# A seventh place for expert weights, a written-out first stretch, and a gather moved behind its sweeps

## The diff under test

The places are laid out anew over slots 2, 0 and 1, in that order, and over a larger part of the arena; there are seven. Expert 0's first stretch is written out: its piece j lies in place j + 1, and its loads wait for the ring slots in the order 2, 0, 1, in halves where a place crosses from one slot to the next. The second stretch's first piece goes to place 0 without a wait. From then on piece j lies in place j, and the seventh place is not filled again. On TensorE the first stretch is written out too, the three stretches left of expert 0 are a loop of their own, and experts 1 to 7 a second loop; before it was one loop for all. The gather of expert 1's tokens goes from ahead of the first sweep to behind the fourth, just ahead of the `down` pieces. The bytes loaded and the arithmetic are the same.

```diff
-        pieces = [ring_flat[:, j * GU:(j + 1) * GU] for j in range(4)]
-        pieces += [ring_flat[:, 4 * GU:4 * GU + ET_A * D], arena[:, LATE_AT:LATE_AT + ET_B * D]]
-        N_PIECES = len(pieces)
-        PIECE_SLOTS = [range(a // SLOT, (b - 1) // SLOT + 1) for a, b in
-                       [(j * GU, (j + 1) * GU) for j in range(4)] + [(4 * GU, 4 * GU + ET_A * D)]]
+        in_slot = [ring_flat[:, i * SLOT:(i + 1) * SLOT] for i in range(RING)]
+        late = arena[:, LATE_AT:LATE_AT + 2 * D + GU + ET_B * D]
+        places = [[(0, 4, late[:, 2 * D:2 * D + GU])],
+                  [(0, 4, in_slot[2][:, 0:GU])],
+                  [(0, 2, in_slot[2][:, GU:GU + 2 * EW]), (2, 2, in_slot[0][:, 0:2 * EW])],
+                  [(0, 4, in_slot[0][:, 2 * EW:2 * EW + GU])],
+                  [(0, 4, in_slot[1][:, 0:ET_A * D])],
+                  [(0, 2, in_slot[1][:, ET_A * D:(ET_A + 2) * D]), (2, 2, late[:, 0:2 * D])],
+                  [(0, 3, late[:, 2 * D + GU:])]]
+
+        def run(j, k, width):
+            for first, n, where in places[j]:
+                if first <= k < first + n:
+                    return where[:, (k - first) * width:(k - first + 1) * width]
+        N_PIECES = 6
+        FIRST_AFTER = {(0, 0): 2, (1, 2): 0, (3, 0): 1}
...
-        EX_LOADS = [16] * (N_PIECES - 1) + [32]
+        EX_LOADS = [16, 16, 32, 16, 16, 32]
+        first_loaded = [sem(f"first_stretch_piece_loaded{i}") for i in range(N_PIECES)]
+        FIRST_LOADS = [16, 32, 16, 16, 32, 32]
...
+            def gate_up(j, w, rows, k, n, where, f0, which):
+                sp.dma_start(where[:, 0:n * EW].rearrange("p (k n) -> p k n", n=EW),
+                             w.rearrange("(k p) n -> p k n", p=P)[:, rows + k:rows + k + n, bass.ds(f0, EW)]).then_inc(which[j], 16)
+
+            def down_pair(j, down, row, where, which):
+                sp.dma_start(where, down[bass.ds(row, 2 * P), :].rearrange("(p s) n -> p (s n)", s=2)).then_inc(which[j], 16)
+
+            def first_stretch(gate, up, down):
+                for j, (w, kh) in enumerate(((gate, 0), (up, 0), (gate, 1), (up, 1))):
+                    for k, n, where in places[j + 1]:
+                        if (j, k) in FIRST_AFTER:
+                            slot = FIRST_AFTER[j, k]
+                            sp.wait_ge(released[slot], t.count[f"released{slot}"] + 1)
+                        gate_up(j, w, 4 * kh, k, n, where, 0, first_loaded)
+                down_pair(4, down, 0, places[5][0][2], first_loaded)
+                sp.wait_ge(z_ready, 8 * TT)
+                down_pair(4, down, 2 * P, places[5][1][2], first_loaded)
+                last = places[6][0][2]
+                down_pair(5, down, ET_A * P, last[:, 0:2 * D], first_loaded)
+                sp.dma_start(last[:, 2 * D:3 * D], down[(ET - 1) * P:ET * P, :]).then_inc(first_loaded[5], 16)
+
+            def expert_stretch(gate, up, down, f0, empty=()):
...
+                    if j not in empty:
                         sp.wait_ge(ex_released[j], t.up(f"ex_released{j}"))
                 for j, (w, kh) in enumerate(((gate, 0), (up, 0), (gate, 1), (up, 1))):
                     place(j)
-                    sp.dma_start(pieces[j].rearrange("p (k n) -> p k n", n=EW),
-                                 w.rearrange("(k p) n -> p k n", p=P)[:, 4 * kh:4 * kh + 4, bass.ds(f0, EW)])\
-                      .then_inc(ex_loaded[j], 16)
+                    for k, n, where in places[j]:
+                        gate_up(j, w, 4 * kh, k, n, where, f0, ex_loaded)
...
+                down_pair(5, down, f0 + ET_A * P, places[5][0][2], ex_loaded)
+                sp.dma_start(places[5][1][2][:, 0:D], down[bass.ds(f0 + (ET - 1) * P, P), :]).then_inc(ex_loaded[5], 16)
...
-                        expert_stretch(gate, up, down, 0, True)
-                        done = 1
+                        first_stretch(gate, up, down)
+                        expert_stretch(gate, up, down, EW, empty=(0,))
+                        done = 2
...
+                def piece_loaded(j, first):
+                    if first:
+                        pe.wait_ge(first_loaded[j], FIRST_LOADS[j])
+                    else:
+                        pe.wait_ge(ex_loaded[j], t.up(f"ex_loaded{j}", EX_LOADS[j]))
...
-                pe.wait_ge(dve_to_pe, t.up("dve_to_pe"))
-                gather(2).then_inc(full_act, 1)
-                pe.wait_ge(drained_act, d_act)
-                claim(3)
                 d_dve = t.value("drained_dve")
-                with pe.Fori(0, N_EXP) as e:
-                    adds = {f"ex_loaded{j}": N_ST * EX_LOADS[j] for j in range(N_PIECES)}
-                    adds.update(hid_ready=2 * N_ST, dve_to_pe=1)
-                    t.enter(e, N_EXP, adds)
-                    y_rows_read = e * 4 + d_act
-                    xe_next_read = e * 4 + (d_act + 1)
-                    yT_half_kept = e * 4 + (d_act + 2)
-                    yT_kept = e * 4 + (d_act + 3)
+
+                def clear():
                     for b in (4, 5):
                         pe.matmul(ps[:, b, 0:8], lhsT=zeros[0:1, 0:P], rhs=zeros[0:1, 0:8], start=True, stop=False,
                                   skip_group_check=True)
+
+                def end_of_expert(kept, more=None):
+                    pe.wait_ge(dve_to_pe, t.up("dve_to_pe"))
+                    pe.wait_ge(drained_act, kept + (d_act + 1))
+                    if more is None:
+                        gather(0)
+                    else:
+                        with pe.If(more):
+                            gather(0)
+                    turn_places()
+                    pe.wait_ge(drained_dve, kept + d_dve)
+                    y_turn(kept + (d_act + 2), kept + (d_act + 3))
+
+                if nth == 0:
+                    pe.wait_ge(drained_act, d_act)
+                    claim(3)
+                    clear()
+                    sweep(0, 0, 0, None, None, first=True)
+                    sweep(1, 0, 2, 1, None, first=True)
+                    sweep(2, 1, 0, 2, gate_full, first=True)
+                    sweep(3, 1, 2, 3, up_full, first=True)
+                    pe.wait_ge(dve_to_pe, t.up("dve_to_pe"))
+                    gather(2).then_inc(full_act, 1)
+                    down(4, 0, ET_A, 4, first=True)
+                    down(5, ET_A, ET_B, 5, half_down, first=True)
+                else:
+                    pe.wait_ge(dve_to_pe, t.up("dve_to_pe"))
+                    gather(2).then_inc(full_act, 1)
+                    pe.wait_ge(drained_act, d_act)
+                    claim(3)
+                per = {f"ex_loaded{j}": EX_LOADS[j] for j in range(N_PIECES)}
+                per.update(hid_ready=2)
+
+                def stretch(behind_first=None, behind_up=None):
+                    sweep(0, 0, 0, None, None)
+                    if behind_first:
+                        behind_first()
+                    sweep(1, 0, 2, 0, None)
+                    if behind_up:
+                        behind_up(0)
+                    sweep(2, 1, 0, 1, gate_full)
+                    sweep(3, 1, 2, 2, up_full)
+                    if behind_up:
+                        behind_up(1)
+                    down(4, 0, ET_A, 3)
+                    down(5, ET_A, ET_B, 4, half_down).then_inc(ex_released[5], 1)
+
+                done = 1 if nth == 0 else 0
+                if nth:
+                    clear()
+                with pe.Fori(0, N_ST - done) as i:
+                    t.enter(i, N_ST - done, per)
+                    stretch()
+                    t.leave()
+                end_of_expert(0)
+                with pe.Fori(0, N_EXP - 1) as e:
+                    adds = {k: N_ST * v for k, v in per.items()}
+                    adds.update(dve_to_pe=1)
+                    t.enter(e, N_EXP - 1, adds)
+
+                    def y_rows_read():
+                        pe.wait_ge(drained_act, e * 4 + (d_act + 4))
+
+                    def scatter_of_last_but_one(part):
+                        with pe.If(e == N_EXP - 2):
+                            with pe.If(i == 1):
+                                if part:
+                                    pe.wait_ge(drained_dve, d_dve + 4 * (N_EXP - 2) + 2)
+                                scatter((part,), 6)
+                    clear()
                     with pe.Fori(0, N_ST) as i:
-                        adds = {f"ex_loaded{j}": EX_LOADS[j] for j in range(N_PIECES)}
-                        adds.update(hid_ready=2)
-                        t.enter(i, N_ST, adds)
-                        sweep(0, 0, 0, None, None)
-                        pe.wait_ge(drained_act, y_rows_read)
-                        sweep(1, 0, 2, 0, None)
-                        with pe.If(e == N_EXP - 1):
-                            with pe.If(i == 1):
-                                scatter((0,), 6)
-                        sweep(2, 1, 0, 1, gate_full)
-                        sweep(3, 1, 2, 2, up_full)
-                        with pe.If(e == N_EXP - 1):
```

(60 more changed lines are left out.)

## The computation

```python
def moe_swiglu(x, router, wg, wu, wd):          # D 1024, F 3584, 8 experts
    t = x.reshape(bsz * s, d)
    top_v, top_i = lax.top_k((t @ router).astype(jnp.float32), TOP_K)
    top_w = jax.nn.softmax(top_v, axis=-1)
    gate = jnp.sum(jax.nn.one_hot(top_i, N_EXPERTS) * top_w[..., None], axis=1)
    y = jnp.zeros((bsz * s, d), jnp.float32)
    for e in range(N_EXPERTS):
        y = y + gate[:, e:e + 1] * swiglu_2(t, wg[e], wu[e], wd[e])
    return y
```

## The kernel as it stood

| | us |
|---|---|
| time, median of 3 runs | 2644.18 |
| the profiled execution's own time | 2647.58 |
| its span | 2645.7 |
| PE busy | 2572.1 (97%) |
| PEld busy | 2088.7 (79%) |
| DVE busy | 1211.8 (46%) |
| ACT busy | 358.0 (14%) |

### Its profile

How to read it: one execution, slowest core, us unless ns; L and a number is a source line. 1 busy time by engine, 2 the same in 40 slices (tenths; PEclk the granted TensorE clock), 3 DMA queues, 4 the chain that set the end, 5 groups by cost and what they waited for, 6 DMA issues and landing times.

```text
span 2645.7 us, 84148 instructions
## 1 busy us (share of the span) xinstructions
PE 2572.1 (97%) x39456; PEld 2088.7 (79%) x39456; DVE 1211.8 (46%) x1963; ACT 358.0 (14%) x757; POOL 22.5 (1%) x36
## 2 busy tenths in 40 slices
PE   8999999999999999999999999999999999999997
PEld 5789667698599466895667965669989899899996
DVE  3678865488588534786368764550000000000011
ACT  2210114100000012100251001520100101000000
POOL 2000000000000000000000000000000000000000
PEclk9999999999999999999999999999999999999999
DMA  7345422655455523555334543359999999999996
GB/s 214 128 146 175 144 99 94 215 162 176 146 177 166 192 96 127 169 169 190 127 128 144 182 170 133 137 187 394 411 410 411 410 410 411 410 411 410 412 410 264
DMA packets 269838, 619.56 MB, mean 234 GB/s; under 512 B 12471, under 2 KB 128445, under 8 KB 257245
## 3 DMA queue, kind: packets, MB, share of 16 engines
q1 hardware_dynamic: 266480, 606.20, 62.0%
q0 software_dynamic: 2656, 10.10, 1.3%
q10 hardware_dynamic: 524, 0.63, 0.1%
HBM read 615.83 MB, written 1.05 MB: 233 GB/s over the span
## 4 chain that ended last, share of the span: by engine, by line
PE 84%; DMA 12%; DVE 2%; SPq 1%; issue 1%; ACT 0%; DVEq 0%
PE ps L1257 25%; PE ps L2027 11%; PE ps L1314 10%; DMA ring<-in_moe_w_down 8%; PE ps L1147 8%; PE ps L2042 7%; PE ps L1158 5%; DMA ring<-in_moe_w_up 3%; PE ps L1350 3%; PE ps L1451 2%; PE ps L1933 1%; SPq L612 1%; PE ps L1901 1%; PE ps L1746 1%; PE ps L2009 1%; PE ps L1988 1%
## 5 line engine op out<-in xcount | busy, mean ns | idle before, releaser
L2027 PE MATMUL ps<-arena,ring 128*64 128x80 f32 x14336 | 513.8, 233 | 22.5 <-DMA ring<-in_moe_w_up 12.1
L2027 PEld LDWEIGHTS ps<-arena,ring 128*64 128x64 f32 x14336 | 502.6, 139 | 31.6 <-issue 14.1
L3087 DVE TENSOR_TENSOR arena<-arena,ps 128x320 f32<-128x320 f32 x64 | 28.6, 446 | 686.5 <-PE ps L2027 686.5
L1257 PE MATMUL ps<-arena 128*64 128x128 f32 x3520 | 211.6, 273 | 0.0
L1147 PE MATMUL ps<-xT,ring 128*128 128x256 f32 (+1 forms) x928 | 205.7, 381 | 1.3 <-DVE arena L2480 0.9
L1257 PE MATMUL ps<-xT,ring 128*64 128x128 f32 x3520 | 202.6, 273 | 0.0
L1257 PE MATMUL ps<-arena,ring 128*64 128x128 f32 x3520 | 201.9, 273 | 0.0
L1147 PEld LDWEIGHTS ps<-xT,ring 128*128 128x128 f32 (+1 forms) x928 | 174.1, 189 | 31.1 <-issue 6.0
L1257 PEld LDWEIGHTS ps<-arena 128*64 128x64 f32 x3520 | 196.7, 137 | 0.0
L1257 PEld LDWEIGHTS ps<-xT,ring 128*64 128x64 f32 x3520 | 193.9, 137 | 3.1 <-issue 2.8
L1257 PEld LDWEIGHTS ps<-arena,ring 128*64 128x64 f32 x3520 | 194.4, 137 | 0.0
(11 more groups left out here) (515 smaller groups left out, 2823.6 us busy)
## 6 DMA issues: line engine op xcount, KB each, us to landing
ring<-in_moe_w_gate SPq DMA_DIRECT2D x64, 1792.0 KB, 20.1
ring<-in_moe_w_up SPq DMA_DIRECT2D x64, 1792.0 KB, 20.8
ring<-in_moe_w_down SPq DMA_DIRECT2D x32, 2048.0 KB, 21.3
ring<-in_ffn_w_gate_up SPq DMA_DIRECT2D x44, 1024.0 KB, 5.3
ring<-in_ffn_w_gate_up SPq DMA_DIRECT2D x88, 512.0 KB, 7.1
arena<-in_moe_w_down SPq DMA_DIRECT2D x32, 1024.0 KB, 17.7
ring<-in_ffn_w_down SPq DMA_DIRECT2D x55, 512.0 KB, 6.3
ring<-in_ffn_w_down SPq DMA_DIRECT2D x25, 1024.0 KB, 5.0
```

What stands on the lines that cost most here:

```text
L1257: ins = pe.matmul(o[h], lhsT=w_of[:, u, k, h], rhs=x_of[:, k, :], start=(k == 0), stop=(k == 3))
L2027: ins = pe.matmul(ps[h, bank, c0:c0 + CAP], lhsT=w_f[:, k, h], rhs=xe[:, 4 * kh + k, :], start=(kh == k == c0 == 0), stop=(kh == 1 and k = ...
L3087: dve.tensor_tensor(hid_e[:, c0 * CAP:(c0 + n) * CAP], silu_e[:, c0 * CAP:(c0 + n) * CAP], ps[:, bank, 0:n * CAP], ALU.mult).then_inc(hid_ ...
```

## On the chip

The edit hardly moved the run time (+0.16%).

The changed kernel takes 2650.07 us (median of 20 runs, 2645.23 to 2653.32) against 2645.07 us for the kernel before (20 runs, 2641.99 to 2648.27). The ratio is 1.0016, 95% interval 1.001 to 1.0022: slower by 2.6 to 5.8 us, small, but clear of zero.

A forecast was written before the change was run, and what follows sets the result against it. The prediction took the kernel as DMA-bound at 410 GB/s from about 1810 us; 5.9 us head start, less 3.5 given back and 2 for code, left about 0.5 to 1 us: 2643.2 us, between 2637.5 and 2649 us.

The forecast's parts named there:

- the holes ahead of that: Idle DMA before the steady loads: 47.9 us waiting for a ring slot, and 3.8 us of full rate lost from 1780 to 1810 us.
- The earlier ring slot: Before the first expert load: starting with the slot that frees first lets one and a half gate/up pieces land there.
- one piece more: By the first sweep seven places hold weights instead of six; the extra 1792 KB piece is 4.5 us at 410 GB/s.
- part of it given back: Around the first two stretches: 3 to 4 us of the head start go back into idle DMA.
- a head start of 5.9 us: At the first sweep: 4.5 us from the extra piece plus some 1.4 us from the first release coming earlier.
- The step that failed first: the code: Second stretch on PE: new code shows half of the first stretch's 4.1 us stalls again, costing 2 us.
- The step that was not seen: ScalarE's order: Gather moved behind the sweeps: 2.4 us of matmuls, second stretch's second sweep about 1 us later; no price for ScalarE's wait.
- The other side: Both loops pay the whole code-fetch idle time, releases 4 to 8 us late, 2650.5 us; slower by over 0.2% has 0.10.
- A slowdown over 0.2%: Whole kernel slower by over 0.2%: chance 0.10.
- 5.9 - 3.5 - 2: Whole kernel: head start less the part given back less new code, leaving a gain of about 0.5 to 1 us.

## Afterwards

### Why the prediction missed

The prediction was 2643.2 us in a range of 2637.5 to 2649 us; the kernel takes 2650.07 us, slower than before (2645.07 us) by a ratio of 1.0016 (1.001 to 1.0022). A gain of 1.0 us was forecast, and a loss of 5.0 us measured.

**The main cause of the slowdown is new code on TensorE.** With only TensorE's program in the changed form (one stretch written out, then a loop for the rest of expert 0, then a loop for the others), and the old places, loads and gather, the kernel took 2649.66 us, 4.1 us more than before (ratio 1.0018, 1.0009 to 1.0027). With two stretches written out it took 2656.78 us (1.004). The loop's first turn is met as new code right behind the written-out stretch: with one stretch written out it showed five fetches of 16 KB, 6.6 us of pauses, and a stretch of 30.9 us instead of 23.3, while the loads of a stretch need 26.8 us. Until TensorE is ahead of the loads, such pauses delay the release of places (there by 4.3 us for the first place that the next stretch frees), and the DMA, which sets the end, moves less: 3.5 us of loading by 1940 us. The second cause is nearly as large: 3.4 us from the gather's new place, by way of a wait on ScalarE. With the gather put back the kernel took 2646.63 us, not told apart from before (ratio 1.0004, 0.9995 to 1.0013), since the new places won back most of what the code cost. The new places without any written-out code were not run, so the code's price is measured with the old places alone.

**What held.** The kernel before is bound by the loads at 410 GB/s from about 1810 us on, the changed one from about 1840 us on but for a dip to 401 GB/s from 1880 to 1940 us, and a change of the time had to come from the holes ahead of that. The earlier ring slot let 3.6 MB more land by 1760 us. The step that one piece more, 4.5 us, would be ahead at the first sweep, with part of it given back, held as well: the changed kernel with its gather put back ahead of the sweeps, which differs from the program in new form alone by its places and their loads, took 2646.63 against 2649.66 us, 3.0 us less. So 1.5 us of this piece went back, where the estimate had been 3 to 4 us of a head start of 5.9 us. The way it goes back is in the trace with the gather put back: all seven places have their load by 1761.65 us, the next load starts at 1778.08 us with the first release, and the DMA moves 244 GB/s from 1770 to 1780 us.

**The step that failed first: the code.** The prediction let the second stretch show half of the first one's 4.1 us of pauses again and priced it at 2 us. The trace of the changed kernel has 4.1 us in four pauses there, the stretch 5.1 us longer than before, and the run with that form alone measured 4.1 us. The first execution of a loop body was the price to copy in full. The 4.1 us read from the first stretch were themselves its sweeps alone; 0.9 us more of such a pause stood among its down pieces.

**The step that was not seen: ScalarE's order.** The gather behind the sweeps was priced as about 1 us later for its 2.4 us of matmuls, and the wait of ScalarE for it at nothing. But ScalarE waits for the gather ahead of expert 0's first silu. So the silu, which in the kernel before had run by 1793.1 us under the sweeps, began at 1794.73 us, and the first down piece at 1795.84 us, 6.65 us after the sweeps' end at 1789.19 us: 2.4 us of gather, 1.56 us of a pause for code within it, and 2.59 us of waiting for the product behind the silu. Then the first 48 matmuls of the down piece ran at the lower of the two clock levels (1.2 GHz) and took 1.5 us more than the next 48. With the gather back ahead of the sweeps the kernel took 2646.63 us, and with only ScalarE's wait moved behind the silus 2646.74 us: 3.4 and 3.3 us less than the 2650.07 us of the full change. In both the granted clock from 1790 to 1800 us was 1.00, where the full change has 0.83. By size this is the larger miss: 3.4 us unseen, against 2.1 us too little for the code.

**The terms by runs.** New code +4.1, the new places with their earlier loads -3.0, the gather by way of ScalarE's wait +3.4. The three are steps of one chain of medians, so it proves nothing that they add up to the whole: +4.5 us against the kernel before at 2645.53 us, its median in the runs made with theirs, or +5.0 us against its 2645.07 us in the runs made with the full change. The last two have an uncertainty near 2.5 us each; that the code costs is outside its interval.

**The other side.** The prediction had named the whole cost of code in both loops as the strongest way to slower, with 2650.5 us. Of that the first loop is what happened. The second loop costs nothing that shows where nothing is written out: two loops took 2645.26 us against 2645.53 us. In the changed kernel it lowers the DMA's rate a little (401 GB/s from 1880 to 1940 us, not 411: 1.5 us). That the median comes within half a microsecond of the 2650.5 us is luck: 3.4 us came from ScalarE's order, which that rival did not have. A slowdown over 0.2% was given a tenth of the chances, which was fair, as the measured one is 0.16%. But the range should have reached 2650.5 us: it was the one rival with a full price in the rows, and the prediction took half of that price without a row for the half. Its sum was rounded upward too: 5.9 - 3.5 - 2 is 0.4 us, and it forecast 1.0.

The Trainium skill, in Runtime: NRT & Kernel Launch, section Instruction fetch mechanics, says that an engine's code is fetched in blocks of 16 KiB (256 instructions) and that TensorE has room for 2048 instructions. The traces agree: most pauses lie 128 matmuls and 128 weight loads apart, the fetches are of 16 KB, and a loop body of 672 matmuls and as many weight loads runs from its second turn on without a pause. That section of the Trainium skill also says that kernels prefer full unrolling where possible, and that the cost of crossing a block is mostly hidden; here the pauses at such crossings were 0.2 to 2.9 us long, most often near 1.6, and writing out made the kernel slower. The measurement decides.

### What to carry to other kernels

Writing out the first turn of a loop has a second price: the loop's body is new code once more, one turn later. Where a stage starts with its buffers full and no lead over the loads, charge each new body its first-turn pauses in full; here, once the engine had run three quick turns, the same pauses cost nothing that showed.

Before an operation is moved on one engine, read the other engines' programs for the place where they wait for its signal. They wait in program order, also ahead of work that does not need it; the silu here waited for a gather it never reads.

A prefetch into idle time is not worth all the bytes that it moves early: 8.8 us of loads came forward here by 1760 us, one place more holds 4.5 us of them until the first release, and the new places with their loads were worth 3.0 us.

### What was not expected of the hardware

New code was slow by a steady measure: 128 matmuls with their weight loads took 4.65 us and the pause behind them was most often 1.56 us, so a block of 16 KB came every 6.2 us, in the written-out stretch as in a loop's first turn. Single pauses were shorter (0.8 us) or longer (2.2 us). Whether the blocks come slowly because the weights fill the DMA queues was not tried. In the second turn of the same loop there was at most one fetch and no pause.
